# Group norm of the prompt outputs moved into the next tile of the recurrence, and the gate products moved among the sample stages

**Trace summary.** The page is one execution under the profiler, slowest core; times in us unless marked ns, Lnnn a source line. Parts: engine busy times, 40 slices in busy tenths (PEclk is TensorE's granted clock), DMA queues, the critical chain, the costliest instruction groups (busy, mean ns, idle before and its releaser), DMA issues.

```text
span 1510.8 us, 33579 instructions
## 1 busy us (share of the span) xinstructions
PE 1433.4 (95%) x14990; PEld 1378.3 (91%) x14990; DVE 713.0 (47%) x859; ACT 513.8 (34%) x661; POOL 29.3 (2%) x28
## 2 busy tenths in 40 slices
PE   5899998999999889899999999999499999999998
PEld 4899998988989885899999999999399999999998
DVE  7745257686753333654334333343864334342332
ACT  5434236454543343233123132232153132131233
POOL 0000001011010000000000000000000000000000
PEclk7999999999999659899999999999799999999999
DMA  5123300000030023113322223221222222223211
GB/s 154 57 84 98 104 1 3 3 3 3 3 58 3 9 54 104 56 57 100 97 84 85 84 84 98 83 96 33 69 86 96 85 84 85 84 85 111 84 58 60
DMA packets 108918, 101.41 MB, mean 67 GB/s; under 512 B 21552, under 2 KB 106872, under 8 KB 108786
## 3 DMA queue, kind: packets, MB, share of 16 engines
q1 hardware_dynamic: 108786, 99.36, 21.1%
HBM read 94.18 MB, written 5.18 MB: 66 GB/s over the span
## 4 chain that ended last, share of the span: by engine, by line
PE 62%; DVE 3%; issue 1%; ACT 1%; DMA 0%; ACTq 0%; DVEq 0%
PE ps L547 54%; PE ps L575 1%; DVE pool_sum L2015 1%; PE ps L561 1%; PE ps L912 1%; PE ps L879 1%; PE ps L1021 1%; PE ps L1020 1%; PE ps L1016 0%; PE ps L1004 0%; DVE r_all L1965 0%; DVE r_all L1960 0%; DVE xs_lo L1972 0%; DMA pool_state_rows<-in_state_pool 0%; DVE pool_diff L2021 0%
## 5 line engine op out<-in xcount | busy, mean ns | idle before, releaser
L547 PE MATMUL ps<-xs_hi,w_hi 128*128 128x272 f32 (+1 forms) x2656 | 555.1, 290 | 17.1 <-DVE xs_lo L1904 8.5
L547 PE MATMUL ps<-xs_hi,w_lo 128*128 128x272 f32 (+1 forms) x2656 | 552.7, 290 | 0.0
L547 PE MATMUL ps<-xs_lo,w_hi 128*128 128x272 f32 (+1 forms) x2656 | 550.6, 289 | 0.0
L547 PEld LDWEIGHTS ps<-xs_hi,w_hi 128*128 128x128 f32 (+1 forms) x2656 | 419.8, 189 | 20.8 <-issue 11.1
L547 PEld LDWEIGHTS ps<-xs_lo,w_hi 128*128 128x128 f32 (+1 forms) x2656 | 419.3, 189 | 0.5
L547 PEld LDWEIGHTS ps<-xs_hi,w_lo 128*128 128x128 f32 (+1 forms) x2656 | 416.0, 189 | 0.5
L1471 DVE TENSOR_TENSOR w_lo<-w_raw,w_hi 128x2048 fp32r<-128x2048 f32 (+1 forms) x83 | 188.7, 2273 | 165.1 <-ACT w_hi L1122 164.5
L1122 ACT ACTIVATE w_hi<-w_raw 128x2048 fp32r<-128x2048 f32 (+1 forms) x83 | 157.1, 1892 | 291.2 <-PE ps L547 285.7
L1822 DVE TENSOR_TENSOR x_res<-x_res,ps 128x544 f32<-128x544 f32 x64 | 46.1, 721 | 207.3 <-PE ps L547 207.3
L1285 ACT ACTIVATE square_tmp<-relu_tmp 128x544 f32<-128x544 f32 x64 | 42.2, 659 | 268.1 <-DVE relu_tmp L1816 268.1
L1816 DVE SCALAR_TENSOR_TENSOR relu_tmp<-ps,rstd 128x544 f32<-128x544 f32 x64 | 46.3, 723 | 130.0 <-PE ps L547 130.0
(11 more groups left out here) (314 smaller groups left out, 1405.7 us busy)
## 6 DMA issues: line engine op xcount, KB each, us to landing
w_raw<-in_ffn_w SPq DMA_DIRECT2D x64, 1024.0 KB, 5.2
w_raw<-in_rwkv_w_rkv SPq DMA_DIRECT2D x12, 1024.0 KB, 5.1
w_raw<-in_rwkv_w_o SPq DMA_DIRECT2D x4, 1024.0 KB, 6.4
x_rows<-in_x_prompt SPq DMA_DIRECT2D x4, 512.0 KB, 5.5
smp_state_rows<-in_state_wkv SPq DMA_DIRECT2D x8, 256.0 KB, 5.8
out_wkv_sample<-smp_state_out SPq DMA_DIRECT2D x8, 256.0 KB
out_y_prompt<-y_rows SPq DMA_DIRECT2D x4, 512.0 KB
w_raw<-in_rwkv_g SPq DMA_DIRECT2D x2, 640.0 KB, 5.6
```

Of the source, the lines that this page charges most:

```text
L547: mm = nc.tensor.matmul(bank(j, h)[0:w, 0:TH], wt[:, kw, c0:c0 + w], xt[:, kx, h * TH:(h + 1) * TH], start=(begins and n == 0 and wt is wh ...
```

**Timings so far.**

| what | value |
|---|---|
| median of 3 runs | 1512.3 us |
| profiled execution: own time, span | 1512.9 us, 1510.8 us |
| PE busy over the span | 1433.4 us (95%) |
| DVE, ACT, POOL busy | 713.0 us (47%), 513.8 us (34%), 29.3 us (2%) |
| PE in 250 to 450 us (tiles of the recurrence) | busy 191.26 us, granted clock 1.00 |
| DVE, ACT in 250 to 450 us | busy 138.35 us, 99.84 us |
| PE starts on the samples, begins the mean of the group norm | 488.64 us, 563.73 us |
| PE waits shown among the samples | 1.85, 2.63, 0.37, 1.34, 1.21, 1.25 and 0.30 us |
| granted clock in 500 to 510, 510 to 520, 520 to 560 us | 0.80, 0.67, 0.50 |
| granted clock in 570 to 598, 598 to 606, 606 to 616 us | 1.00, 0.73, 0.54 |
| first matmul of the output projection | 610.94 us |

**Reference program.**

```python
def rwkv7_time_mix(...):
    ...
    g = jax.nn.sigmoid(xg @ g1) @ g2
    ...
    S, y = wkv7_scan(wkv_prev.astype(f32), r_h, hd(decay), k_h, v_h, -kk, kk * a_h)
    mu = jnp.mean(y, axis=-1, keepdims=True)                 # per head of 64 channels
    var = jnp.mean(jnp.square(y - mu), axis=-1, keepdims=True)
    y = ((y - mu) * lax.rsqrt(var + GN_EPS)).reshape(B, T, D) * gn_w + gn_b
    bonus = jnp.sum(r_h * k_h * r_k, axis=-1, keepdims=True) * v_h
    y = (y + bonus.reshape(B, T, D)).astype(x.dtype)
    out = (y * g) @ w_o
    return out, x[:, -1], S.astype(wkv_prev.dtype), v_first
```

**Change tried.** The output of the recurrence for the prompt is now made with the 64 tokens of a chunk on the partitions and a head's 64 channels along the row (the two operands of the output matmuls change places). The norm of tile i is done while tile i+1 is worked on (that of the last tile among the samples): DVE sums each row, GpSimd takes the mean off, ACT squares, DVE sums again, ACT and DVE make the inverse root, GpSimd scales, and PE turns the tile back by 32 matmuls with an identity. The four gate jobs of the prompt, of 512 columns each, stand among the samples' steps, as do bias, bonus, gating and most of the splits; the samples' 32 tokens have a small mean, variance and gate of their own. The samples' states move to other buffers, so that the first two weight units of the projection can be loaded sooner. The loops over tiles of ACT, DVE and GpSimd are unrolled. The diff, cut to its core:

```diff
--- before.py
+++ after.py
...
+SMP_JOBS = ("wpre", "apre", "norm2", "s0t0", "s0t1", "s0t2", "s0t3", "Q", "M", "gate0", "P2", "sgate", "tBK", "XT2", "tV",
+            "YT", "bonus", "gate1", "GY", "tG", "gate2", "U", "gate3", "YU", "smean", "SS0", "svar", "SS1", "TO0", "SS2",
+            "TO1", "SS3", "TO2", "TO3")
...
+CHAIN = ("sum", "mean", "centred", "squared", "square_sum", "root", "inverse", "scaled")
...
-        S0T = at("smp_state", [P, NB // 2, KT, 2, HD], o_raw)
-        SO = at("smp_state_out", [P, NB // 2, D], ww(0))
+        S0T = [at(f"smp_state{q}", [P, KT, 2, HD], ww((0, 1, 4, 5)[q])) for q in range(NB // 2)]
+        SO = [at(f"smp_state_out{q}", [P, D], ww((0, 1, 4, 5)[q])) for q in range(NB // 2)]
...
-        G2A, G2B = at("g2_a", [P, D], o_a), at("g2_b", [LG - P, D], o_a + 4096)
-        GG = at("gn_gate", [P, KT, T], o_a + 8192)
-        GR = at("gn_rstd", [P, T], o_a + 8192 + FB)[HROWS]
-        GQ = at("gn_squares", [P, KT, T], o_b + FB)
+        G2A, G2B = at("g2_a", [P, D], slots[15]), at("g2_b", [LG - P, D], slots[16])
+        GRS = at("smp_rstd", [P, KT, NS], o_s)
+        SGT = at("smp_gate", [P, KT, NS], o_s + 2560)
+        GQS = at("smp_squares", [P, KT, NS], o_l + 1024)
+        GG = at("gn_gate", [P, KT, T], o_b + FB)
+        GHI, GLO = at("gated_hi", [P, KT, T], o_b + FB, F32R), at("gated_lo", [P, KT, T], o_b, F32R)
...
-            wait_emptied(sp, js("GY"))
+            wait_filled(sp, js("apre"))
             sp.dma_start(G2A[:], a["rwkv_g2"][0, 0:P]).then_inc(g2_loaded, 16)
             sp.dma_start(G2B[:], a["rwkv_g2"][0, P:LG]).then_inc(g2_loaded, 16)
+            sp_unit(sp, U_WO, wo_v[:, :, 0:UW])
+            sp.wait_ge(out_stored, 16 * stores[0])
+            sp_unit(sp, U_WO + 1, wo_v[:, :, UW:2 * UW])
             for b in range(NB):
                 rows = slice(b % 2 * HD, (b % 2 + 1) * HD)
                 wait_emptied(sp, js(f"TO{b // 2}"))
                 store(sp, o["wkv_sample"][0, b].rearrange("h v k -> v h k"),
-                      SO[rows, b // 2].rearrange("v (h k) -> v h k", k=HD))
-            for n in range(4):
+                      SO[b // 2][rows].rearrange("v (h k) -> v h k", k=HD))
+            for n in range(2, 4):
...
-                    mm = nc.tensor.matmul(bank(j, 0)[ch, g * HD:(g + 1) * HD], ST[ch, g, :], AR[ch, 2 * g + c, 1, :],
+                    mm = nc.tensor.matmul(bank(j, 0)[ch, g * HD:(g + 1) * HD], AR[ch, 2 * g + c, 1, :], ST[ch, g, :],
...
+                if c == 0 and i:
+                    pe_turn_y(pe, i - 1, jw(i, "YT"))
...
-                                              UV[:, c, n * HD:(n + 1) * HD], RBK[:, p, 2 * g + c, :], start=True, stop=True)
+                                              RBK[:, p, 2 * g + c, :], UV[:, c, n * HD:(n + 1) * HD], start=True, stop=True)
+            mm.then_inc(filled, 2)
+
+        def pe_turn_y(pe, t, j):
+
+            wait_free(pe, j)
+            w_chain(pe, t, "scaled")
+            for g in range(KT):
+                for c in range(2):
+                    for p in range(2):
+                        rows = slice(p * HD, (p + 1) * HD)
+                        at0 = t * P + c * HD
+                        mm = nc.tensor.matmul(bank(j, g // 4)[rows, (g % 4) * P + c * HD:(g % 4) * P + (c + 1) * HD],
+                                              R[rows, g, at0:at0 + HD], CC["I64"][rows, :], start=True, stop=True)
...
+            def gate(m):
+                j = js(f"gate{m}")
+                wait_free(pe, j)
+                if m == 0:
+                    pe.wait_ge(g2_loaded, 32)
+                for e in range(2):
+                    cols = slice((2 * m + e) * P, (2 * m + e + 1) * P)
+                    nc.tensor.matmul(bank(j, e), G2A[:, cols], GH[:, 0, 0:SEQ], start=True, stop=False)
+                    mm = nc.tensor.matmul(bank(j, e), G2B[:, cols], GH[0:LG - P, 1, 0:SEQ], start=False, stop=True)
+                mm.then_inc(filled, 2)
...
+            def sample_mean():
+                j = js("smean")
+                wait_free(pe, j)
+                wait_emptied(pe, js("YU"))
+                nc.tensor.matmul(bank(j, 0)[:, 0:KT * NS].rearrange("p (a b) -> p a b", a=KT), bmean, R[:, :, SEQ:T],
+                                 start=True, stop=True).then_inc(filled, 2)
+
+            def sample_var():
+                j = js("svar")
+                wait_free(pe, j)
+                pe.wait_ge(gn_smp, SMP_NORM.index("squared") + 1)
+                nc.tensor.matmul(bank(j, 0)[:, 0:KT * NS], bones, GQS[:].rearrange("p a b -> p (a b)"),
+                                 start=True, stop=True).then_inc(filled, 2)
+
...
             mm.then_inc(filled, 2)
+            gate(0)
             wait_emptied(pe, js("Q"))
             wait_emptied(pe, js("M"))
             square("P2", SM["P1T"], SM["P1"])
+            sample_gate()
...
+            pe_turn_y(pe, TILES - 1, js("YT"))
             s_dve(pe, "ZR")
             pairsum("bonus", SM["Z"])
+            gate(1)
...
+            gate(2)
...
+            gate(3)
...
+            sample_mean()
+            sums(0)
+            sample_var()
+            sums(1)
+            out_rows(0)
+            sums(2)
+            out_rows(1)
+            sums(3)
+            out_rows(2)
...
-            for what, k in GN_JOBS:
-                j = jg(what, k)
-                wait_free(pe, j)
-                if what == "var":
-                    for kk in range(KT):
-                        pe.wait_ge(gn_squared, kk + 1)
-                        for h in range(2):
-                            mm = nc.tensor.matmul(bank(j, h)[0:NH, 0:TH], CT[:, c0 - 2 * kk:c0 - 2 * kk + NH],
-                                                  GQ[:, kk, h * TH:(h + 1) * TH], start=(kk == 0), stop=(kk == KT - 1))
-                    mm.then_inc(filled, 2)
-                    continue
-                if (what, k) == ("gate", 0):
-                    pe.wait_ge(g2_loaded, 32)
-                if what == "spread":
-                    pe.wait_ge(gn_rstd, 1)
-                for h in range(2):
-                    cols = slice(h * TH, (h + 1) * TH)
-                    out = bank(j, h)[:, 0:TH]
-                    if what == "mean":
-                        mm = nc.tensor.matmul(out, bmean, R[:, k, cols], start=True, stop=True)
-                    elif what == "spread":
-                        mm = nc.tensor.matmul(out, HR[:, k, :], GR[:, cols], start=True, stop=True)
-                    else:
-                        nc.tensor.matmul(out, G2A[:, k * P:(k + 1) * P], GH[:, 0, cols], start=True, stop=False)
-                        mm = nc.tensor.matmul(out, G2B[:, k * P:(k + 1) * P], GH[0:LG - P, 1, cols],
-                                              start=False, stop=True)
-                mm.then_inc(filled, 2)
-            ready = lambda pe, m, k: pe.wait_ge(gn_lo, k + 1)
+            pe.wait_ge(gn_lo, KT + 1)
             for n in range(4):
-                pe_unit(pe, U_WO + n, J_WO + 2 * n, XSH[1], XSL[1], ((0, P), (P, P)), ready if n == 0 else None)
+                pe_unit(pe, U_WO + n, J_WO + 2 * n, GHI, GLO, ((0, P), (P, P)))
...
+        def act_centred_squares(eng, t):
+            w_chain(eng, t, "centred")
+            act(gn_scratch(t), R[:, :, t * P:(t + 1) * P], ACT.Square).then_inc(gn_chain, 1)
+
+        def act_root_squares(eng, t):
+            w_chain(eng, t, "square_sum")
+            act(GVAR[:], GVAR[:], ACT.Sqrt, bias=CC["eps"][:, 1:2], scale=1.0 / HD).then_inc(gn_chain, 1)
+
...
+        def act_turned_y(eng, t, j):
+            wait_filled(eng, j)
+            act(R[:, :, t * P:(t + 1) * P].rearrange("p (e g) n -> p e g n", e=2),
+                both(j).rearrange("p e (g n) -> p e g n", g=4), ACT.Copy).then_inc(emptied[j % 4], 2)
...
+                if c == 0 and i:
+                    act_turned_y(eng, i - 1, jw(i, "YT"))
+            if not last:
+                act(TINY[:], CC["eps"][0:1, 0:1], ACT.Tanh)
...
+        def dve_centre(eng, t, j):
+            y = chunk_rows(R[:, :, t * P:(t + 1) * P])
+            wait_emptied(eng, j)
+            nc.vector.tensor_reduce(GSUM[:], y, mybir.AxisListType.X, ADD).then_inc(gn_chain, 1)
+            w_chain(eng, t, "sum")
+            ts(GSUM[:], GSUM[:], 1.0 / HD, None, MUL).then_inc(gn_chain, 1)
+
+        def dve_square_sums(eng, t):
+            w_chain(eng, t, "squared")
+            nc.vector.tensor_reduce(GVAR[:], chunk_rows(gn_scratch(t)), mybir.AxisListType.X, ADD).then_inc(gn_chain, 1)
+
+        def dve_scale(eng, t):
+            w_chain(eng, t, "root")
+            nc.vector.reciprocal(GVAR[:], GVAR[:]).then_inc(gn_chain, 1)
...
+            if i:
+                dve_centre(eng, i - 1, jw(i - 1, "YU"))
...
+                if h == 0 and i:
+                    dve_square_sums(eng, i - 1)
...
+            if i:
+                dve_scale(eng, i - 1)
...
+            def biased(k):
+                if k == 0:
+                    w_kept(eng, TILES - 1, "bonus")
```

(180 more changed lines are left out.)

91 lines of the change are left out of this document (44 added, 47 removed).

**Estimate beforehand.** PE, busy 95% of the span, was taken to set the time between last tile and steady projection. 55.9 - 22 - 7 - 5 + 4 - 4 + 4 gave about 26 us faster: 1486 us, 1474 to 1500 in 8 of 10 cases.

**Effect.** Faster: a run takes 1.4% less time than it did.

The changed kernel took 1492.9 us (median of four runs, 1488.4 to 1493.1) against 1511.8 us for the kernel before, a ratio of 0.9859 with a 95% interval of 0.9826 to 0.9892. The profiled execution took 1493.14 us with a span of 1491.2 us, 19.6 us less than the span before. Six later runs gave 1476.9 to 1492.9 us (median 1479.1), against 1514.7 us for the kernel before in the same set of runs; the experiments come to that.

What follows compares the result with a forecast made beforehand.

Steps and rivals of the forecast that it cites:

- two terms: Charges at the samples: 22 us for the prompt's gates, 5 us for the samples' own gate, mean and variance.
- lower costs of turning and of waiting: Charged: 7 us for turning tiles back; 4 us of new PE waits at the samples' end, against 4 us of waits filled.
- The main cause: Between samples and projection: PE products for mean (7.68 us), sums of squares (7.51) and spreading (11.84) go, together 27 us.
- The projection's first unit: Start of the output projection: paced by DVE before, operands now ready beforehand, giving some 8 us more.
- The norm hides in the tiles: Recurrence tiles: DVE and ACT have room (138 and 100 us of 200); turning back costs 4 us in three tiles.
- The term that was mis-sized: the gates: Prompt's gates among the samples: 16 matmuls, 16 us at full clock, taken as 20 to 24 us for a lower clock.
- The samples' own gate, mean and variance: Added PE work at the samples, said to cost 5 us with its waits.
- The waits: Among the samples: gates fill about 4 us of 9 us of PE waits; 4 us of new waits from DVE's queue.
- The other small products: Samples' small matmuls: if the wide gates hold the clock up, they gain some microseconds, counted as 4.
- 55.9 us removed: From 563.7 to 619.6 us, between last tile and steady projection: both ends together, 55.9 us go.
- The prediction's way to the other side: Gates 32 us at 1.2 GHz, three tiles wait 3 us each, samples' end holds PE 15 us: about 1518 us; slower 0.02.

Runs made afterwards that it cites:

- the execution at 1479 us: The changed kernel, unaltered, run once more and profiled: 1478.98 us; the six runs of that set had a median of 1479.1 us.

**Why the prediction was right.**

The prediction was 1486 us, 26 us faster, within 1474 to 1500 us. It came out at 1492.9 us, 18.9 us faster, and at 1476.9 to 1492.9 us in six later runs. The mechanism was right: TensorE work and TensorE waiting between the last tile and the projection set the time. The closeness of the number is in part luck: two terms were 6 and 4.4 us too small, lower costs of turning and of waiting made up for part of it, and 1486 us lies between the two groups of times that the changed kernel has (four runs at 1477 to 1479 us, six at 1487 to 1493 us). Point by point:

- **The main cause: 27 us of TensorE work left the serial path.** The claim was that TensorE bounds the kernel and goes from the samples through the group norm to the projection with hardly a gap, so that the products for the mean (7.7 us), the sums of squares (7.5 us) and the spreading (11.8 us) are paid in full. With 48 products of the same shapes put back into the changed kernel at that place, 25.05 us in its trace, both groups of its times rose by 25.5 us (median against median), from 1477 to 1479 us to 1503 to 1505 us, and from 1487 to 1493 us to 1514 to 1521 us. No other engine waits for these products. Of the 11.8 us for the spreading some 4 were the clock: its 16 products have as many columns as the 7.5 us groups, but the granted clock fell under them from 1.00 to 0.50.
- **The projection's first unit.** Some 8 us were forecast, as the price of VectorE's pace. Before, the first unit's tiles came so late that without a wait it would have begun at 619.6 us and not at 610.9 us. After, it begins at 599.57 us, its third output tile is taken at 618.30 us against 637.60 us, and its first unit waits for nothing. Of the 8.7 us all but 0.7 are won. But VectorE's pace was only about half of them: the three waits for it add up to 4.0 us (1.18, 1.76 and 1.07). Some 3.4 us more, an estimate from the rows, were products at 1.2 GHz from 610.9 to 615.2 and from 622.2 to 625.5 us, 0.45 us from row to row against 0.25. That part is clock and not pace: the first stretch follows the spreading, the second follows the waits, and after the change both are gone. With the 48 products put back the first came back: twelve rows of the projection took 5.4 us instead of 3. Even with the gates behind the samples, and gating and splitting after them, the first unit waited 0.2 us only. Two vector operations a group less (the scaling from PSUM and the bonus are done earlier) would explain that; it was not tried by itself.
- **The norm hides in the tiles.** Forecast were 4 us for three tiles. The samples begin 2.85 us later than before. In the other profiled kernels, whose tiles have the same code, they begin between 489.05 and 491.43 us, so 0.4 to 2.9 us later; why they differ was not looked into. A tile costs about 1.9 us for turning it back, less a wait ahead of the next step that it covers. VectorE went from 138.4 to 142.8 us of 200 in the tiles, ScalarE from 99.8 to 105.2, and GpSimd takes 1.90 us for a centring or a scaling. TensorE was busy for 192.5 us of these 200, before for 191.3 us.
- **The term that was mis-sized: the gates.** 20 to 24 us were forecast for them among the samples, from 16 us at the full clock; they took 28.0 us in the execution at 1493 us: three of four jobs at 1.2 GHz, 8 us each, one at 2.4 GHz, 4.1 us. Moved into one block behind the samples' bonus they took 16.8 us, and behind the samples 17.5 us. In the execution at 1479 us they took 19.1 us where they are. So the forecast lay between what the executions at 1493 and at 1479 us show.
- **The samples' own gate, mean and variance** were put at 5 us and took 9.4 us at 1.2 GHz: 16 products of 32 columns for the gate alone took 7.1 us, nearly as much as a whole job of four products of 512 columns at the same clock (8.0 us). The waits were better than forecast: 5.9 us against 8.95 us before, where 4 us filled and 4 us new had been expected to cancel. The other small products gained 3.3 us where 4 had been counted.

The sum with the measured terms of the execution at 1493 us: 55.9 us removed, less 28.0 for the gates, 4.9 for turning (2.85 in the tiles, 2.0 at the samples) and 9.4 for the samples' small norm and gate, plus 3.0 of waits and 3.3 of small products: about 20 us. The first three output tiles of the projection take 0.7 us longer than reckoned. About 0.3 us of it is a gap ahead of the second unit at 611.7 us: ScalarE begins the split of its weights only at 607.52 us, after 6.58 us of idle time that the store of the samples' states ended. The rest lies in the way the start was reckoned back, from when VectorE takes a tile. So 19.3 us remain at the third tile, against 19.6 us for the spans.

The prediction's way to the other side (gates at 32 us, 3 us more in each of three tiles, 15 us at the samples' end) was given as about 1518 us; these terms on top of 1486 us make 1520 us. Only its first part came, and not in full: 28.0 us for the gates.

What the prediction did not see is that the time of the changed kernel depends on the execution. The same instructions from 491.5 us on end at 599.8 us or at 586.0 us, as the clock steps fall. The kernel with the gates behind the samples has no such spread (1485.7 to 1488.7 us in ten runs). The change has two parts, then: the norm in the tiles carries the gain by itself (1486.3 and 1487.5 us with the gates behind the samples, 27 us below the kernel before in the same sets of runs), and putting the gates among the samples is worth between 8 us gained and 6 us lost. What sets the clock in an execution was not settled. Four wide products put into the 3.9 us wait of TensorE ahead of the first gates, with 2.2 us still idle before them, left the times at 1477 to 1494 us. The moved buffers of the samples' states and the unrolled loops were not tried by themselves.

The Trainium skill, in "TensorE: Matmul & The Clock Gate", Part 1, says that the clock is held at half until the engine has been busy for a while and that being busy releases it. This trace does not bear that out as it stands: from 510 to 530 us TensorE was busy for 20.00 of 20 us, the first 5.6 of them with gate products of 512 columns, and the granted clock was 0.50; in the kernel before it fell from 1.00 to 0.50 between 598 and 611 us with TensorE never idle. The same section of the Trainium skill says that a kernel's count of slow products varies from run to run with the phase of the chip's own counting; that fits the two kinds of execution here, but no run here shows that it is the cause.

**What to carry to other kernels.**

Where TensorE is the bound, a reduction along channels by matmul with a block matrix is worth turning into a reduction along the row on another engine, if a long stage of other work can cover the chain; count the turning back (here 1.9 us a tile) against the products removed. A group of products under which the clock falls also slows what stands behind it, so look at the rows behind it too before its price is set. Before wide products are moved into the gaps of a stage of small ones, look at the granted clock of that stage: the gaps filled here were worth 4.8 us, and the half clock cost 11 us on the products moved. Take more than four runs of a kernel whose clock changes within a stage: here the median of four runs and that of six more were 14 us apart.

**What the runs showed of the hardware that was not expected.**

- A busy TensorE can stay at 1.2 GHz: 20 us of work without a gap at a granted clock of 0.50 (510 to 530 us), among it 5.6 us of products of 512 columns.
- A busy TensorE can also fall to 1.2 GHz without an idle moment: under the 16 products with 16 rows and 272 columns the granted clock went from 1.00 to 0.71 (599.2 to 605 us) and 0.50 (605 to 610.9 us) before, and with such products put back from 1.00 (612.5 to 617 us) to 0.54 (617 to 622.45 us). The products of 272 columns with 128 rows ahead of them had held 1.00.
- One kernel, the same order of work: 94.6 us or 108.3 us for the samples and gates, with more waiting in the quick execution (8.2 against 5.9 us), so the difference is the clock. Ten runs of the changed kernel fall into four at 1476.9 to 1479.3 us and six at 1487.4 to 1493.1 us, none between; both kinds came up within one set of six runs.
- fp32 products of few columns stay dear: 0.44 us for one product of 32 columns (the samples' gate) against 2.0 us for one of 512 columns (the prompt's gates), both at 1.2 GHz, so 4.5 times the time for 16 times the columns.
